# One-hot tiles laid token by token with doubled operands, expert inputs loaded during the spread stage, low parts and pair sums moved in the finish stage, three rows normed before the last steps

## What was changed

In the finish stage the low parts `low_y` and `low_x1` move from DVE to GpSimd, and `pairs(n)` moves from behind `gated` of the next body to the end of its own body, behind the last `keys`.

In the spread stage the one-hot tiles are laid out as (token, key), so that a token's 128 keys stand side by side. So that DVE still reads two neighbouring equal values, `col`, `gh` and `gl` hold each value twice and the compares run over pairs of keys. `iota` shrinks to 128 values a partition. The 27 parts of gating are spread over the first 38 batches in place of 44. `t2` goes; its value is written over `tg`, and `pp_read` is raised behind the second operation in place of the first. The late weights come in ten pieces of one tile in place of five of two.

A new `Ahead` holds buffers that outlive the spread stage: the experts' `xh`, `xl`, both slices of `ut`, and `room`, which is `gbuf` in the spread stage and `yt`, `fetched` and `vt` in the experts stage. SyncE loads the first three behind `load(1)` in the spread stage. The wait for the stores of `g` leaves the end of the spread stage; `room_free` makes the same wait in the experts stage, on SyncE ahead of `g` and on GpSimd ahead of the first fetch.

In the tail the three fetched rows are normed in steps 129 to 131 of the 136, each behind `low_v`; only six rows are left behind the last step.

The diff, cut:

```diff
-    PIECE = 2
-    def __init__(self, nc, stack, a, stage, first, tiles):
+    def __init__(self, nc, stack, a, stage, first, tiles, piece):
...
# finish stage, GpSimd
+                low_y(0)
                 mix(0)
+                low_y(1)
                 normalize(0)
+                low_x1(0)
                 def body(n, slot):
                     if n != LAST:
                         mix(n + 1)
+                        if n + 2 <= LAST:
+                            low_y(n + 2)
                         normalize(n + 1)
+                        low_x1(n + 1)
# finish stage, DVE
                     if more:
                         gated(n + 1)
                     if n > 0:
-                        pairs(n - 1)
                         choices(range(0, PH // 2))
...
-                    if n + 2 <= LAST:
-                        low_y(n + 2)
...
-                    if more:
-                        low_x1(n + 1)
                     keys(n, 3)
+                    pairs(n)
...
+class Ahead:
+    def __init__(self, nc, stack):
+        s = Space(nc, stack, "ahead")
+        self.xh, self.xl = s.sb("xh", [P, KT, DENSE], F16), s.sb("xl", [P, KT, DENSE], F16)
+        self.ut = s.sb("ut", [P, 2, D])
+        self.room = s.sb("room", [P, 2 * KEYS * UNIT])
+    def load(self, sp, a):
+        sp.dma_start(self.xh[:], a.xh[:, :, 0:DENSE]).then_inc(self.x_loaded, 16)
+        sp.dma_start(self.xl[:], a.xl[:, :, 0:DENSE]).then_inc(self.x_loaded, 16)
+        for e in range(2):
+            sp.dma_start(self.ut[:, e], a.uT[e]).then_inc(self.u_loaded[e], 16)
+    def room_free(self, eng):
+        units = DENSE // UNIT
+        for q in range(2):
+            eng.wait_ge(self.g_stored[q], 16 * ((units + 1 - q) // 2))
# spread stage
-            lo, hi = (len(steps) * k // len(batches) for k in (at, at + 1))
+            lo, hi = (min(len(steps), len(steps) * k // (len(batches) - 6)) for k in (at, at + 1))
-            return values.rearrange("p (g t) -> p g t", t=QT).unsqueeze(2).broadcast_to([P, G, KEYS, QT])
+            return values.unsqueeze(2).broadcast_to([P, BT, KEYS // 2, 2])
...
                 load(1)
+                ahead.load(sp, a)
...
                 sp.wait_ge(base_stored, 16 * (LAST + 1))
-                for q in range(2):
-                    sp.wait_ge(g_stored[q], 16 * ((units + 1 - q) // 2))
...
-                            pe.matmul(o, hot_c[:, at % 2, q, :, t], hot_h[:, at % 2, q, :, t], start=True, stop=False)
-                            mm = pe.matmul(o, hot_c[:, at % 2, q, :, t], hot_l[:, at % 2, q, :, t], start=False, stop=True)
+                            columns_t, now = hot_c[:, at % 2, QT * q + t, :], QT * q + t
+                            pe.matmul(o, columns_t, hot_h[:, at % 2, now, :], start=True, stop=False)
+                            mm = pe.matmul(o, columns_t, hot_l[:, at % 2, now, :], start=False, stop=True)
...
-                    dve.tensor_tensor(hot_r[:], numbers, spread(col[:, 0, now]), ALU.is_equal)
+                    dve.tensor_tensor(by_pair(hot_r[:]), numbers, spread(col[:, 0, now]), ALU.is_equal)
...
# experts stage
                 sp.dma_start(place[:], a.place).then_inc(place_loaded, 16)
-                load_u(0)
-                sp.dma_start(xh[:], a.xh[:, :, 0:DENSE]).then_inc(x_loaded, 16)
-                sp.dma_start(xl[:], a.xl[:, :, 0:DENSE]).then_inc(x_loaded, 16)
                 sp.dma_start(xg[:], a.x1[DENSE:T].rearrange("(b p) d -> p b d", p=P)).then_inc(const_loaded, 16)
-                load_u(1)
+                ahead.room_free(sp)
                 load_g(0)
...
                 pool.wait_ge(place_loaded, 16)
+                ahead.room_free(pool)
...
                         low_v(e - ROWS + 1)
+                    if 0 <= e - KEYS - 1 < GB:
+                        dve.wait_ge(gain_loaded, 32)
+                        statistics(e - KEYS - 1)
+                        gain_of(e - KEYS - 1)
                 add_slice(KEYS - 1)
-                for k in range(LAST + 1):
+                for k in range(GB, LAST + 1):
                     statistics(k)
```

121 lines of the change are left out of this document (67 added, 54 removed).

## The computation

```python
mix = sigmoid(ga) * (ya @ wa) + sigmoid(gc) * (yc @ wc)
x1 = layer_norm(ALPHA * x + mix @ wo, l1g, l1b)
# experts: per token 8 heads, two lists of 128 keys each
s = einsum('thcd,hcnd->thcn', (x1 @ wq), subkeys)
sv, si = top_k(s, 16)                       # per half
cand = sv[:, :, 0, :, None] + sv[:, :, 1, None, :]
fv, fi = top_k(cand, 16)                    # of the pair sums
e = i1 * 128 + i2                           # i1, i2 looked up in si by fi
g = softmax(fv)
f = einsum('thk,thkd->td', g * gelu(einsum('thkd,td->thk', u_tab[e], x1)), v_tab[e])
e_gate = sigmoid(x1 @ wpg) * (p @ wpp)
y = layer_norm(ALPHA * x1 + f + e_gate, l2g, l2b)
```

## Baseline

| quantity | value |
|---|---|
| three runs, us | 3583.72, 3580.22, 3581.17 |
| their median, us | 3581.17 |
| the profiled execution, us | 3578.18 |
| its span in the trace, us | 3576.4 |
| PE busy | 3159.2 us, 88% |
| DVE busy | 2467.1 us, 69% |
| ScalarE (ACT) busy | 830.5 us, 23% |
| GpSimd (POOL) busy | 1174.1 us, 33% |

### Its profile

The page is one execution under the profiler, slowest core; times in us unless marked ns, Lnnn a source line. Parts: engine busy times, 40 slices in busy tenths (PEclk is TensorE's granted clock), DMA queues, the critical chain, the costliest instruction groups (busy, mean ns, idle before and its releaser), DMA issues.

```text
span 3576.4 us, 52868 instructions
## 1 busy us (share of the span) xinstructions
PE 3159.2 (88%) x21424; PEld 2162.3 (60%) x21424; DVE 2467.1 (69%) x4415; ACT 830.5 (23%) x1155; POOL 1174.1 (33%) x849
## 2 busy tenths in 40 slices
PE   5699966489999648994799999999999999999994
PEld 2455555267777536772466666666666666666663
DVE  4111055339999967774888888878888888888864
ACT  3111123211221133441222222222222222222221
POOL 0000000011111000003766666666655555555533
PEclk8899968599999869997999999999999999999997
DMA  6311133556766357779989999999998999999971
GB/s 193 99 57 57 52 134 105 197 162 203 229 202 200 105 156 192 184 187 323 358 319 320 316 317 322 321 316 319 328 327 317 319 320 321 315 320 319 322 252 62
DMA packets 484831, 846.67 MB, mean 237 GB/s; under 512 B 241800, under 2 KB 285232, under 8 KB 480368
## 3 DMA queue, kind: packets, MB, share of 16 engines
q1 hardware_dynamic: 374016, 440.89, 37.4%
q0 software_dynamic: 110592, 402.70, 32.6%
HBM read 751.62 MB, written 93.19 MB: 236 GB/s over the span
## 4 chain that ended last, share of the span: by engine, by line
PE 49%; POOL 1%; DMA 1%; DVE 1%; DVEq 1%; issue 0%; SPq 0%; POOLq 0%
PE experts_ps L1633 26%; PE experts_ps L1620 24%; POOL experts_fetched L1699 1%; DMA experts_fetched<-in_u_rows,experts_place 1%; DMA experts_yg<-scratch_base 0%; DVEq L1759 0%; SPq L1571 0%; DVE experts_stats L126 0%; POOL experts_rstd L137 0%; SPq L1559 0%; DVEq L127 0%; DVE experts_fetched L1738 0%; DVE experts_ul L1718 0%; POOL experts_fetched L1705 0%; SPq L1562 0%
## 5 line engine op out<-in xcount | busy, mean ns | idle before, releaser
L1620 PE MATMUL experts_ps<-experts_xh,experts_uh 128*128 128x352 f16 x2048 | 644.3, 315 | 60.6 <-DMA experts_xl<-scratch_xl 42.5
L1699 POOL DMA_INDIRECT experts_fetched<-in_u_rows,experts_place x384 | 557.9, 1453 | 347.2 <-DVE experts_dot L1738 261.5
L1633 PE MATMUL experts_ps<-experts_hh,experts_vh 128*128 128x352 f16 x2048 | 640.8, 313 | 8.2 <-DVE experts_vl L1723 8.2
L1620 PE MATMUL experts_ps<-experts_xl,experts_uh 128*128 128x352 f16 x2048 | 644.2, 315 | 0.0
L1620 PE MATMUL experts_ps<-experts_xh,experts_ul 128*128 128x352 f16 x2048 | 643.8, 314 | 0.0
L1633 PE MATMUL experts_ps<-experts_hl,experts_vh 128*128 128x352 f16 x2048 | 640.7, 313 | 0.0
L1633 PE MATMUL experts_ps<-experts_hh,experts_vl 128*128 128x352 f16 x2048 | 640.6, 313 | 0.0
L1699 POOL DMA_INDIRECT experts_fetched<-in_v_rows,experts_place x384 | 506.0, 1318 | 409.4 <-DVE experts_yg L1743 324.5
L1743 DVE SCALAR_TENSOR_TENSOR experts_yg<-experts_fetched,experts_hs,experts_yg 128x1024 f32<-128x1024 f32 x384 | 469.5, 1276 | 0.1
L1738 DVE CUSTOM_DVE_ANT_0 experts_fetched<-experts_fetched,experts_xg 128x1024 f32<-128x1024 f32 x384 | 450.3, 1219 | 15.3 <-DMA experts_fetched<-in_u_rows,experts_place 10.9
L1671 ACT ACTIVATE experts_act_a<-experts_ps 128x704 f32<-128x704 f32 x128 | 96.8, 756 | 1279.0 <-PE experts_ps L1620 1279.0
(11 more groups left out here) (248 smaller groups left out, 4542.3 us busy)
## 6 DMA issues: line engine op xcount, KB each, us to landing
finish_wq<-in_wq SPq DMA_DIRECT2D x36, 2048.0 KB, 9.9
experts_ut<-in_uT SPq DMA_DIRECT2D x128, 512.0 KB
experts_vt<-in_v_slices SPq DMA_DIRECT2D x128, 512.0 KB, 6.7
scratch_g<-spread_gbuf SPq DMA_DIRECT2D x11, 4096.0 KB, 21.0
experts_g<-scratch_g SPq DMA_DIRECT2D x128, 352.0 KB, 5.8
scratch_z<-project_z SPq DMA_DIRECT2D x10, 1984.0 KB, 7.1
project_piece<-in_w_in SPq DMA_DIRECT2D x15, 1024.0 KB, 5.7
mix_za<-scratch_z SPq DMA_DIRECT2D x10, 960.0 KB, 5.1
```

The costliest lines, as they stand in the source:

```text
L1620: mm = pe.matmul(ps[:, 2 * (e % 2) + c, 0:CH], w[:, e % 2, k, :], x[:, k, c * CH:(c + 1) * CH], start=k == 0 and j == 0, stop=k == KT - 1 ...
L1633: mm = pe.matmul(ps[:, 4 + 2 * (w % 2) + c, 0:CH], v[:, w % 2, m, :], h[:, turn % 2, m, c * CH:(c + 1) * CH], start=m == 0 and j == 0, sto ...
L1699: pool.indirect_dma_start(fetched[:, slot], None, u_rows if q < HALF else v_rows, bass.IndirectOffsetOnAxis(ap=place[:, b, k:k + 1], axis= ...
```

## A guess before measuring

PE bounds the value matmuls and the spread stage, where stores of `g` come next. Finish -5.5, spread and experts start -38.4, tail -10.3, semaphore clearing +1.4: -52.8 us, so 3528 us, range 3505 to 3560.

## Measured

New time over old: 0.984, so faster.

The changed kernel takes 3523.08 us (median of four runs, 3522.62 to 3523.99) against 3580.69 us before, a ratio of 0.984 with a 95% interval of 0.9823 to 0.9857: 1.6% faster. The forecast was 3528. The profiled execution's span is 3522.2 us against 3576.4, 54.2 us less, where the working had 52.8.

A forecast was written before the change was run, and what follows sets the result against it.

The forecast's parts named there:

- What bounds: PE full from 1752 to 3523 us, untouched by the change; in the spread stage PE paces, busy 285 of 308 us.
- Finish stage: Moved pair sums and low parts free DVE 4.6 us per block: -5.5 us in sum, bounds -10 and +12.
- Hot matmuls: Spread stage, PE: contiguous operands bring the pace from 0.12 to 0.056 us, 87 us less PE work.
- rivals 3 and 4: Spread stage: 3, hot matmuls stay at 0.12, 3558 us, chance 0.07; 4, paired compares slow DVE, 3659, chance 0.05.
- What is late next: the stores: Spread stage: stores of `g` set the pace, 272 us; last landing 24.5 us earlier, bounds -37.5 and -1.5.
- The queue's chain: Spread stage, SyncE's in-order queue: store of `g`, wait for base store's landing, four loads, next store; 26.1 us a cycle.
- The first store: Spread stage: first store of `g` about 5 us later because weights come in ten pieces; bounds 0 and 9.
- The 8 us for the clock: Spread stage: PE's lower clock behind gaps adds 8 us, bounds 0 and 27.
- Rival 1: Spread stage: PE hardly drops its clock, first store on time, -37.5; finish -9: about 3512 us, chance 0.14.
- rival 2: Spread stage: PE's lower clock grows its 198 us to 285, stage no shorter: 3553 to 3558 us, chance 0.14.
- Start of the experts stage: Up to the first use of a fetched row: early loads -11.0 us, barrier passed during the store -2.9.
- Tail: Behind the value steps: three fetched rows normed early, -10.3 us, bounds -11 and -7.

The follow-up runs named there:

- Wide pieces: Changed kernel with `g` laid out in DRAM so two neighbouring experts' values stand together, in pieces of 512 bytes: span 3521.0 us against 3522.2.

## Review

### Why the prediction was right, and where it was not

- **What bounds.** Right for the value matmuls (1770.3 and 1770.9 us) and for PE in the spread stage of before: the old layout alone costs 36 us.
- **Finish stage.** Right in each mechanism (pair sum 0.29, no steady wait for `t1`, and a hold-up by the moved `low_y`, 1.77 us of DVE in six blocks where 2.35 was charged). The passes of GpSimd were put at 2.35 and take 2.12 by themselves. The size: 8.4 us forecast as 5.5, and then only 2.8 of it in the timed runs, since the spread stage's end gave a part back, for a reason that stays open. No rival of the working had this; the bounds (-10 and +12) cover it.
- **Hot matmuls.** 0.055, forecast 0.056, the four passes at 1.22; rivals 3 and 4 fall by one row each. The Trainium skill (page "TensorE: Matmul & The Clock Gate", section "Back-to-back issue gap") gives some 81 ns as the sustained distance of weight loads and matmuls of 128 columns; the measurement, 55 ns over batches of 32 matmuls, decides against it here.
- **What is late next: the stores.** This step failed, though its number came out (272 us plus 8 forecast from first store to last landing, 274.7 measured). Wide pieces took 4.7 us from the store that was timed and nothing from the cycle. What set the cycle was the relay of DVE and PE. The working had the signs: DVE at 226 plus 3 us over 44 batches is 20.8 us a unit, to which gating waits come, and it added PE's 20 us as if both ran freely side by side. It left out that each waits for the other within two batches: from the last weight piece to the last tile DVE takes 272.6 us, of which it is busy 234.8 and waits 27.3 for PE. That the forecast's time came out is, for this term, luck. The queue's chain was real and happened to be as long, so that rows of the trace alone could not tell the two apart.
- **The packing of gating** was read as harmless, two bare cycles at the end; it cost 11 us.
- **The first store** came 8.9 us later, not 5, at the upper bound of 9: ten small pieces wait for load, split and subtraction, with DVE idle in between, and the last is subtracted 7.5 us later than before. But the packing of the gating has a hand in it too: with ten pieces and gating over 44 batches, where one of the two gating parts ahead of the first unit's last batch falls behind it, the first store is issued at 58.5 us, only 1.2 later than before. **The 8 us for the clock** can't be told from the relay's waits; the clock did fall (0.93, then 0.83), behind gaps in PE's work, and the run with gating over 44 batches has a lower clock (0.89) and a shorter stage. Together the two terms were 13 us and the trace has 11.6, so the errors cancelled. Rival 1 (no loss of clock) and rival 2 (a full PE at a low clock) are both refuted by 150 of 183 us at 0.93.
- **Start of the experts stage.** Right: 14.9 us for 13.9 forecast; taking the early loads away gives 10.3 of the 11.0 back, and the 90.0 us behind stayed at 89.9.
- **Tail.** 10.3 us were right for the first dense row (12.5 to 2.2). A step was missed: the third early row's shift waits on GpSimd behind the fourth row's deviation, and its 2.34 us then lie beside L1797. The Trainium skill (page "SBUF — State Buffer", section "Who interferes with whom") states that a DVE instruction with two SBUF inputs and a GpSimd instruction that reads SBUF exclude each other; the trace agrees (2.29 beside 0.16, and 0.16 where the pass is elsewhere). One more semaphore clearing was put at 1.4 us and is about 0.7.

### What to carry to other kernels

When two chains of waits come out equally long on paper, one row of the trace can't tell which one bounds: shorten one of them alone and look whether the last tile, not the total, moves. Two engines that hand each other double buffers can make a bound of their own well above either one's busy time (here some 26 us a unit, with DVE busy 88% of the time); look for the step at which one stands in order for the other's newest work, and let it do that step one round later. What is issued behind a large store in the same queue waits for it, whichever way its own wait is written.

### What had not been expected of the hardware

- An issue behind a 4 MB store in pieces of 256 bytes is held on SyncE until the store is nearly through: 13.7 us for a base store, 16.2 to 16.4 us for the place numbers; 11.4 us with pieces of 512 bytes.
- Doubling the pieces to 512 bytes shortened the store from 21.2 to 16.5 us, not by half.
- A low part of 1,024 elements, 1.23 us on DVE, takes GpSimd 2.12 us by itself, where a sum of two rows takes it 2.35; begun shortly behind a DVE compare of 4,096 elements it took 3.87, and DVE's next operation 4.06 in place of 2.29.
